# A mixer-and-experts layer: x1 held in weight buffers, the last stage's multiplications shared with GpSimd, and the scan summed relative to chunk middles

## The diff under test

In the recurrence, VectorE first reduces the first half of each chunk of logarithms to one number, subtracts that number from the chunk's first element, and then runs the sums, so that they come out relative to the middle; the subtraction over the whole tile goes. The clamp of the exponents goes as well: the exponentials are bounded by exp(80) in the same operation that multiplies them with queries and keys, and f - 1 is made on ScalarE. Most of x1 (16 of 18 tiles, two to a load) and the three rows (two gates and the final norm) are loaded during the last expert, x1 into the ring and into weight buffers which that expert doesn't use. In the last stage GpSimd multiplies the odd tiles by the gate row, and there are four buffers in place of three.

```diff
+                        nc.scalar.activation(km[r][:], f_in[r][:, u], ACT.Copy, bias=-1.0)
...
                 def sums(j, u):
                     s = j * 2 + u
                     for r in range(2):
                         dve.wait_ge(g_ready[r], s + 1)
-                        nc.vector.tensor_tensor_scan(rev(r, cum[r]), rev(r, reset[r]), rev(r, g[r]), 0.0, ALU.mult, ALU.add)
+                        c = chunks(g[r])
+                        half = c[:, :, :, 0:16] if r == 0 else c[:, :, ::-1, 16:32]
+                        nc.vector.tensor_reduce(mids[:, r], half, AX.X, ALU.add)
+                    dve.drain()
+                    for r in range(2):
+                        nc.vector.tensor_tensor(at(g[r], FIRST[r], r), at(g[r], FIRST[r], r), mids[:, r], ALU.subtract)
+                    dve.drain()
+                    for r in range(2):
+                        dve.wait_ge(e_ready[r], s + 1)
+                        nc.vector.tensor_tensor_scan(rev(r, ex[r]), rev(r, reset[r]), rev(r, g[r]), 0.0, ALU.mult, ALU.add
+                                                     ).then_inc(cum_ready[r], 1)
                     dve.drain()
                 def exponents(j, u):
                     s = j * 2 + u
-                    for r in range(2):
-                        dve.wait_ge(e_ready[r], s + 1)
-                        mid = cum[r][:].rearrange("p (n c) -> p n c", c=CHUNK)[:, :, MID[r]]
-                        nc.vector.tensor_tensor(per_chunk(ex[r][:]), per_chunk(cum[r][:]), wide(mid), ALU.subtract)
                     if not isinstance(s, int) or s:
                         dve.wait_ge(fac_ready, s)
                     for r in range(2):
-                        nc.vector.tensor_tensor(lm[:, r], at(cum[r], LAST[r], r), at(cum[r], MID[r], r), ALU.subtract)
-                        nc.vector.tensor_copy(ends[:, r], at(cum[r], LAST[r], r))
-                    dve.drain()
-                    for r in range(2):
-                        nc.vector.tensor_scalar(ex[r][:], ex[r][:], 80.0, -80.0, ALU.min, ALU.max).then_inc(cum_ready[r], 1)
+                        nc.vector.tensor_copy(lm[:, r], at(ex[r], LAST[r], r))
+                    dve.drain()
+                    nc.vector.tensor_tensor(ends[:], mids[:], lm[:], ALU.add)
                     X = cross(sx)
+                    for r in range(2):
+                        nc.vector.tensor_tensor(X[:, r, :, 0:7:3], mids[:, r, :, 1:CPT], lm[:, r, :, 0:3], ALU.add)
+                    dve.drain()
                     nc.vector.tensor_tensor_scan(sx[:, IN:IN + 32], head0[:], ends[:].rearrange("p r h c -> p (r h c)"), 0.0, ALU.mult, ALU.add)
-                    for r in range(2):
-                        nc.vector.tensor_tensor(X[:, r, :, 0:7:3], at(cum[r], MID[r], r, 1, CPT), lm[:, r, :, 0:3], ALU.add)
                     dve.drain()
                     nc.vector.tensor_tensor(sx[:, QS:QS + 32], sx[:, IN:IN + 32], lm[:].rearrange("p r h c -> p (r h c)"), ALU.subtract)
...
-                        nc.vector.tensor_tensor(qt[r][:], q_in[r][:, u], e1[r][:], ALU.mult)
-                        nc.vector.scalar_tensor_tensor(kt[r][:], f_in[r][:, u], 1.0, e2[r][:], ALU.subtract, ALU.mult
-                                                       ).then_inc(qk_ready[r], 1)
+                        nc.vector.scalar_tensor_tensor(qt[r][:], e1[r][:], MOST, q_in[r][:, u], ALU.min, ALU.mult)
+                        nc.vector.scalar_tensor_tensor(kt[r][:], e2[r][:], MOST, km[r][:], ALU.min, ALU.mult).then_inc(qk_ready[r], 1)
...
+                for v in range(2):
+                    sp.dma_start(keep["g2"][:, v], mrows[v, 3].partition_broadcast(P)).then_inc(held_in, 16)
+                sp.dma_start(keep["fn"][:], io["final_norm"].partition_broadcast(P)).then_inc(held_in, 16)
+                for i in range(HELD // 2):
+                    sp.wait_ge(wl_ready, E * CHUNKS + min(i, RING - 1) + 1)
+                    sp.dma_start(x1_pair(keep, i), io["x1"][bass.ts(i, 2 * P), :].rearrange("(c p) d -> p c d", p=P)).then_inc(held_in, 16)
+                sp.wait_ge(held_in, 16 * (3 + HELD // 2))
...
+HELD = 16
+def x1_pair(keep, i):
+    if i < RING:
+        return keep["raw"][:, i].rearrange("p (c d) -> p c d", c=2)
+    t = keep["w1a_h" if i < RING + 2 else "w1a_l"][:, 0].rearrange("p k h n -> p (k h n)").bitcast(F32)
+    return t[:, i % 2 * 2 * D:i % 2 * 2 * D + 2 * D].rearrange("p (c d) -> p c d", c=2)
...
-        BUF = 3
-        r, x1 = sb("c_r", [P, BUF, D]), sb("c_x1", [P, BUF, D])
+        BUF = 4
+        r, x1 = sb("c_r", [P, BUF, D]), sb("c_x1", [P, NT - HELD, D])
         y, o = sb("c_y", [P, BUF, D]), sb("c_o", [P, BUF, D])
-        g2, fn, junk = sb("c_g2", [P, 2, D]), sb("c_fn", [P, D]), sb("c_junk", [P, D])
+        g2, fn, junk = keep["g2"], keep["fn"], sb("c_junk", [P, D])
...
-                    u = t % BUF
-                    sp.dma_start(r[:, u], io["ffn"][t * P:(t + 1) * P, :]).then_inc(r_in[u], 16)
-                    sp.dma_start(x1[:, u], io["x1"][t * P:(t + 1) * P, :]).then_inc(r_in[u], 16)
-                load(0)
-                for dst, src in ((g2[:, 0], mrows[0, 3].partition_broadcast(P)), (g2[:, 1], mrows[1, 3].partition_broadcast(P)),
-                                 (fn[:], io["final_norm"].partition_broadcast(P))):
-                    sp.dma_start(dst, src).then_inc(rows_in, 16)
-                for t in range(1, BUF):
+                    sp.dma_start(r[:, t % BUF], io["ffn"][t * P:(t + 1) * P, :]).then_inc(r_in[t % BUF], 16)
+                for t in range(BUF):
                     load(t)
+                sp.dma_start(x1[:], io["x1"][HELD * P:T, :].rearrange("(c p) d -> p c d", p=P)).then_inc(x1_in, 16)
...
+                def scaled(t):
+                    pool.wait_ge(r_in[t % BUF], 16 * (t // BUF) + 16)
+                    if t >= BUF:
+                        pool.wait_ge(o_r, t - BUF + 1)
+                    nc.gpsimd.tensor_tensor(y[:, t % BUF], r[:, t % BUF], g2[:, rows_of(t)], ALU.mult).then_inc(m_r, 1)
                 nc.gpsimd.memset(mhalf[:], -0.5)
                 pool.drain()
+                scaled(1)
                 for t in range(NT):
                     u = t % BUF
                     pool.wait_ge(ss_r, t + 1)
                     nc.gpsimd.tensor_scalar(ms[:, u:u + 1], ss[:, u:u + 1], 1.0 / D, EPS, ALU.mult, ALU.add).then_inc(ms_r, 1)
                     pool.wait_ge(ms_r, t + 1)
                     nc.gpsimd.tensor_tensor(rstd[:, u:u + 1], ms[:, u:u + 1], mhalf[:], ALU.pow).then_inc(rstd_r, 1)
+                    if t % 2 == 0 and t + 3 < NT:
+                        scaled(t + 3)
...
-                    u, v = t % BUF, 0 if t < CTX // P else 1
-                    dve.wait_ge(r_in[u], 32 * (t // BUF) + 32)
-                    if t == 0:
-                        dve.wait_ge(rows_in, 48)
-                    nc.vector.tensor_tensor(y[:, u], r[:, u], g2[:, v], ALU.mult)
-                    dve.drain()
-                    nc.vector.tensor_tensor(y[:, u], y[:, u], x1[:, u], ALU.add).then_inc(y_r, 1)
+                    u = t % BUF
+                    if t % 2:
+                        dve.wait_ge(m_r, t // 2 + 1)
+                    else:
+                        dve.wait_ge(r_in[u], 16 * (t // BUF) + 16)
+                        nc.vector.tensor_tensor(y[:, u], r[:, u], g2[:, rows_of(t)], ALU.mult)
+                        dve.drain()
+                    if t == HELD:
+                        dve.wait_ge(x1_in, 16)
+                    held = x1_pair(keep, t // 2)[:, t % 2] if t < HELD else x1[:, t - HELD]
+                    nc.vector.tensor_tensor(y[:, u], y[:, u], held, ALU.add).then_inc(y_r, 1)
```

More of the change, by code:

```diff
@@ L23 @@
+import math
 from contextlib import ExitStack
@@ L642, in stage_scan @@
         f_in, q_in, v_in = sb("s_f", [P, 2, W]), sb("s_q", [P, 2, W]), sb("s_v", [P, 2, W])
-        g, cum, ex = sb("s_g", [P, W]), sb("s_cum", [P, W]), sb("s_ex", [P, W])
+        g, km, ex = sb("s_g", [P, W]), sb("s_km", [P, W]), sb("s_ex", [P, W])
         e1, e2 = sb("s_e1", [P, W]), sb("s_e2", [P, W])
@@ L650, in stage_scan @@
         lm, head0 = one("s_lm", [P, 2, HEADS, CPT]), one("s_head0", [P, 32])
-        ends = one("s_ends", [P, 2, HEADS, CPT])
+        ends, mids = one("s_ends", [P, 2, HEADS, CPT]), one("s_mids", [P, 2, HEADS, CPT])
         NX = 7
@@ L672, in stage_scan @@
         o_all = keep["o_all"]
-        MID, LAST = (15, 16), (31, 0)
+        MOST = math.exp(80.0)
+        FIRST, LAST = (0, 31), (31, 0)
         place = lambda r, c: c if r == 0 else CPT - 1 - c
         chunks = lambda t: t[:].rearrange("p (h c i) -> p h c i", h=HEADS, i=CHUNK)
-        per_chunk = lambda t: t.rearrange("p (n c) -> p n c", c=CHUNK)
-        wide = lambda t: t.unsqueeze(2).to_broadcast([P, 16, CHUNK])
         def at(t, pos, r, c0=0, c1=CPT):
@@ L858, in exponents @@
                     for r in range(2):
```

(29 more changed lines are left out.)

## What the kernel has to compute

```python
def gla_chunk_scan(q, k, v, g, s0):       # per chunk of CHUNK = 32 tokens, 4 heads of 128
    ...
    def step(S, inp):
        qc, kc, vc, gc = inp
        cum = jnp.cumsum(gc, axis=2)
        diff = cum[:, :, :, None, :] - cum[:, :, None, :, :]
        decay = jnp.exp(jnp.where(lower, diff, -jnp.inf))
        scores = jnp.einsum('bhtk,bhtsk,bhsk->bhts', qc, decay, kc)
        o = (jnp.einsum('bhts,bhsv->bhtv', scores, vc)
             + jnp.einsum('bhtk,bhkv->bhtv', qc * jnp.exp(cum), S))
        last = cum[:, :, -1:, :]
        S = (jnp.exp(last[:, :, 0, :])[..., None] * S
             + jnp.einsum('bhsk,bhsv->bhkv', kc * jnp.exp(last - cum), vc))
        return S, o
...
    x = x + gate2 * moe_ffn(h2, ...)      # top 4 of 32 experts, three 1024x1024 matrices each
...
y = rms_norm(x, final_norm)
```

## Baseline

| what | value |
|---|---|
| median of three runs | 4908.99 us (4899.35 to 4914.68) |
| the profiled execution | 4907.05 us, span 4905.4 us |
| busy: TensorE, VectorE, ScalarE, GpSimd | 4390.3, 2502.3, 1917.3, 1065.0 us |
| 1122 to 1420 us (298 us, recurrence): busy TensorE, VectorE, ScalarE, GpSimd | 206.13, 290.63, 145.67, 200.94 us |
| 4820 to 4905 us (85 us, last stage): busy VectorE, ScalarE, GpSimd; DMA share | 65.14, 20.70, 40.14 us; 0.93 |
| first load of the last stage issued at | 4819.21 us |
| last VectorE operation starts at | 4900.45 us |

### One profiled run, no edit

How to read it: one execution, slowest core, us unless ns; L and a number is a source line. 1 busy time by engine, 2 the same in 40 slices (tenths; PEclk the granted TensorE clock), 3 DMA queues, 4 the chain that set the end, 5 groups by cost and what they waited for, 6 DMA issues and landing times. The chain is left out here.

```text
span 4905.4 us, 99094 instructions
## 1 busy us (share of the span) xinstructions
PE 4390.3 (90%) x38679; PEld 2832.2 (58%) x38680; DVE 2502.3 (51%) x3140; ACT 1917.3 (39%) x2234; POOL 1065.0 (22%) x1067
## 2 busy tenths in 40 slices
PE   6999999985653999678999999999999999999992
PEld 3445555435652666355666666666666666666661
DVE  5361000008974556556453646665467646445645
ACT  6121222214443212325453545554466545444542
POOL 1000000005650100012222222222223223222223
PEclk7999999997876999689999999999999999999996
DMA  7211211213326443337453645766477647445636
GB/s 284 72 70 70 79 69 74 83 48 113 90 76 183 143 134 122 147 125 240 141 179 99 232 150 192 257 219 206 138 244 254 238 139 244 139 139 161 222 107 250
DMA packets 260231, 756.94 MB, mean 154 GB/s; under 512 B 40096, under 2 KB 125152, under 8 KB 206912
## 3 DMA queue, kind: packets, MB, share of 16 engines
q1 hardware_dynamic: 209056, 595.27, 34.0%
q0 software_dynamic: 48512, 151.28, 12.1%
q10 hardware_dynamic: 2592, 9.44, 0.5%
HBM read 623.50 MB, written 132.42 MB: 154 GB/s over the span
## 5 line engine op out<-in xcount | busy, mean ns | idle before, releaser
L2039 PE MATMUL e_pg<-e_w1a_h,e_xT 128*64 128x512 f16 x5088 | 797.7, 380 | 37.7 <-ACT e_xT L1912 29.3
L2039 PE MATMUL e_po<-e_w2h,e_aT 128*64 128x512 f16 x5088 | 796.9, 380 | 10.9 <-ACT e_aT L1908 10.9
L2039 PE MATMUL e_pg<-e_w1b_h,e_xT 128*64 128x512 f16 x5088 | 795.5, 379 | 0.0
L1868 POOL DMA_INDIRECT ffn<-e_out,e_dcur x159 | 335.4, 2109 | 1143.9 <-ACT e_out L1919 838.6
L596 PE MATMUL p_acc<-hT_hi,p_wh 128*128 128x512 f16 (+1 forms) x1440 | 516.5, 359 | 9.5 <-DVE p_wl L487 9.5
L2039 PE MATMUL e_pg<-e_w1a_l,e_xT 128*64 128x512 f16 x2544 | 522.0, 380 | 0.0
L2039 PE MATMUL e_po<-e_w2l,e_aT 128*64 128x512 f16 x2544 | 521.6, 380 | 0.0
L2039 PE MATMUL e_pg<-e_w1b_l,e_xT 128*64 128x512 f16 x2544 | 521.0, 379 | 0.0
L597 PE MATMUL p_acc<-hT_lo,p_wh 128*128 128x512 f16 (+1 forms) x1440 | 516.5, 359 | 0.0
L598 PE MATMUL p_acc<-hT_hi,p_wl 128*128 128x512 f16 (+1 forms) x1440 | 516.5, 359 | 0.0
L2039 PEld LDWEIGHTS e_pg<-e_w1a_h,e_xT 128*64 128x64 f16 x5088 | 353.7, 110 | 241.1 <-issue 54.3
(11 more groups left out here) (310 smaller groups left out, 7115.7 us busy)
## 6 DMA issues: line engine op xcount, KB each, us to landing
e_raw<-w_gate_up SPq DMA_DIRECT2D x256, 1024.0 KB, 7.0
e_raw<-w_down SPq DMA_DIRECT2D x128, 1024.0 KB, 7.6
proj<-p_ob POOLq DMA_DIRECT2D x32, 1152.0 KB, 4.6
m_w<-w_ada SPq DMA_DIRECT2D x12, 2048.0 KB, 12.2
p_raw<-w_in SPq DMA_DIRECT2D x36, 512.0 KB, 4.1
g_sg<-proj SPq DMA_DIRECT2D x9, 2048.0 KB, 11.5
e_bias<-b_gate_up SPq DMA_DIRECT2D x64, 256.0 KB
n_x<-x SPq DMA_DIRECT2D x18, 512.0 KB, 12.4
```

The lines of the kernel that those rows point to most:

```text
L1868: pool.indirect_dma_start(ffn_rows, bass.IndirectOffsetOnAxis(ap=dcur[:], axis=0), out[:], None, compute_op=ALU.add).then_inc(out_done, 16)
L2039: mm = nc.tensor.matmul(to[HALF[h]], stationary(q), w(h), start=on, stop=off)
```

## Forecast, written ahead of the run

The prediction took VectorE, working without gaps, to bound the recurrence, with a separate limit in the last stage. It summed 4909 - 52 (recurrence) - 4 (early loads) - 3 (last loop) + 2 (delayed gathers) = 4852 us, range 4832 to 4880.

## On the chip

The edit saved 0.54% of the run time.

The changed kernel takes 4880.82 us (median of five runs, 4872.81 to 4884.74) against 4905.35 us for the kernel before in five runs beside it: a ratio of 0.9946, 95% interval 0.993 to 0.9961. That is 24.5 us saved where 57 were forecast. The profiled execution spans 4883.1 us against 4905.4 us.

The account below looks back on a forecast made before the run.

Parts of the forecast that it names:

- the 52 us forecast: Recurrence stage: net 2.9 us less of a 17.2 us step, 52 us over 18 steps.
- the early loads: Start of the last stage: with rows and most of x1 resident, 4 us saved of an 11 us wait.
- VectorE bounds the recurrence: Recurrence: VectorE works without gaps, 17.19 us a step; time taken out there shortens the stage until another loop binds.
- ScalarE's two added copies: Recurrence: ScalarE's extra copies take about 1.2 us a step, expected off the path.
- What leaves VectorE: Recurrence: subtraction of the middle and clamp go, 1.26 and 0.79 us each, two of each, 4.1 us a step.
- The two reductions: Recurrence: added reductions over half the elements, 0.35 us each, estimated from the rate of the removed passes.
- What comes in: Recurrence: two reductions at 0.35 us each, about 0.5 us for a small addition and a drain; small subtractions only change places.
- lost in the last expert: Last expert: loading 9.5 MB during it can delay gathers, 2 us lost.
- The last loop: Last stage: one 1.2 us pass of each two leaves VectorE, from 7.79 us for two tiles; 3 us gained overall.
- a queue on GpSimd: Last stage: GpSimd's multiplication stands ahead of the next tile's small operations, for which VectorE already waits 0.44 us.
- the other side that it named: Recurrence step stays 17.2 us, GpSimd slows last stage 2 us a pair, loads stall last expert: 4927 us; slower, 0.02.
- faster by over 0.3%: Whole kernel: faster by over 0.3% with chance 0.92, within 0.3% with 0.06, slower with 0.02.

## Looking back

### Why the prediction missed

The main cause of the outcome is the recurrence stage, 29.3 us shorter in the traces; a run with that part alone was 30 us faster by its ratio. It gave little more than half of the 52 us forecast, because VectorE, which sets that stage's pace, got part of the time back as waits for GpSimd. In the last stage such waits turned a small expected gain into a loss of 9.2 us between the two traces, which the early loads (7.7 us) just failed to pay. These three (29.3 + 7.7 - 9.2) make 27.8 us; the medians differ by 24.5 us, and stretches of unchanged code alone differ by 5 us between the traces.

- That VectorE bounds the recurrence, and would go on doing so: right. It has next to no gaps in the new step of 15.4 us, and with 1.6 us of its waiting taken away (GpSimd's last scalings shortened) the step fell at once to 13.81 us. ScalarE's two added copies, forecast as harmless, were: between 1130 and 1385 us VectorE waited 0.3 us for ScalarE.
- What leaves VectorE, forecast as 4.1 us a step: right, 4.08 us. The two reductions, forecast as 0.7 us from the rate of the removed passes, took 0.81. That rate doesn't give 0.7 us: half of 1.26 and of 0.79 us is 0.63 and 0.40 us for each. That the figure came close is in part luck.
- What comes in, forecast as 1.2 us a step in all: this step failed. It was 2.29 us. The new work itself was cheaper than forecast, 0.63 us net of small operations that went. The term that failed is one that the prediction put at nothing without a reason: it took the operations that stay at their old lengths, and they grew by 1.66 us a step. The lengths of VectorE's operations depend on what GpSimd runs beside them. The two subtractions that were taken out, 128x512, took 2.56 us in a step but 1.29 us in the stage's first step, before GpSimd had begun: half of their time had been waiting. With them gone, the operations behind them moved up beside GpSimd's work and did the waiting: two additions of 32 and 8 columns grew from 0.19 and 0.17 to 0.93 and 1.07 us, and the running sums from 3.22 to 3.79 us a step. Others among the small operations became shorter, so that these grew by 1.09 us together. For the two additions the cause is shown: with the GpSimd operations next to them cut short they took 0.19 and 0.20 us. For the running sums no run isolates it, but the trace bears it out: in the stage's first step, without GpSimd, the two took 2.34 us, and 3.62 us in later steps beside it. Net 1.79 us a step, not 2.9, over 18 steps about 32 us, not 52.
- The early loads, forecast as 4 us saved and 2 us lost in the last expert: the first, given without a working, was mis-sized; the second did not show. The wait at the start of the last stage fell from 10.98 to 3.32 us, 7.7 us. From the expert stage's first load to the last stage's it took 2690.4 us before and 2690.6 us after, and 2695 to 2707 us in three other executions with the same expert work, so that 2 us either way can't be seen.
- The last loop, forecast to gain 3 us: wrong in direction. The prediction saw that GpSimd is slow and stands ahead of the small operations, and priced a queue on GpSimd; the other side that it named, a last stage slower by 2 us for two tiles, came half true with 1.05 us. What cost was VectorE's own norm. It is released by the same small operation behind which GpSimd starts its multiplication; GpSimd starts 0.07 us earlier, and the norm, with its two inputs in SBUF, takes 3.36 in place of 1.28 us. That outweighs the 1.29 us of the multiplication moved away: 8.84 us for two tiles in place of 7.79. With the multiplications back on VectorE alone the pair took 7.79 us again and the stage 9.5 us less. The rows that told it stood in the trace of the kernel before: GpSimd's two 128x512 passes took 5.02 us beside busy VectorE, the last two of the same shape in a step 2.07 us, and the same two passes 2.98 us at the end of the stage, with VectorE nearly idle. Most of the difference is waiting, and in the other order VectorE has it.

The Trainium skill, "SBUF — State Buffer", section "Summary: rules for kernel authors", says that when VectorE has two SBUF inputs while a GpSimd instruction reads SBUF, the second to issue "fully blocks" until the first is done. The traces of the last stage agree: the norm that started 0.07 us behind the multiplication ended 1.08 us after its end, and with the multiplication cut in two it waited for one half only, 2.28 us in place of 3.36.

The range, 4832 to 4880 us, was too narrow at its upper end: it allowed that a size was off, not that both stages would pay for the same kind of wait. The forecast "faster by over 0.3%" came true, as the ratio of 0.9946 shows, with about half of the saving.

### What to carry to other kernels

Work moved from VectorE to GpSimd isn't beside VectorE when both read two tiles from SBUF: look at what VectorE runs at the moment GpSimd's operation starts, and price it as a wait of up to the whole GpSimd instruction. When an operation that is long by waiting is taken out, its waiting passes to the operation that takes its place, so price the removal at the length that the same shape has elsewhere in the trace (0.68 us here, not 1.3). In the stage's first step, without GpSimd, subtraction and clamp together took 1.90 us of VectorE's time and not 4.08; less the 0.63 us of new work that is 1.27 us a step, an estimate on the low side of the 1.79 us measured, where the full lengths less 0.63 us give 3.45 us. Expect also small operations to be the ones that grow. A change made of several parts is worth running part by part: this one with its multiplications left on VectorE had a ratio of 0.9926 rather than 0.9946; the intervals of the two overlap, and it is the last stage, 78.2 us rather than 87.7 us, that shows the gain.

### What the runs showed of the hardware that was not expected

- An addition on 8 columns can take 1.07 us on VectorE, where it takes 0.17 us with no GpSimd operation in its way: it ended 0.03 us after the GpSimd operation of 128x512 beside it, which takes 1.05 us.
- It isn't only operations with two inputs that are long beside GpSimd. The clamp has one input, and two of 128x512 took 0.76 us before GpSimd had begun and 1.68 us in a later step. No run isolates why.
- The two engines alternate. With GpSimd's multiplication in two instructions, VectorE had its turn between them, the second half took 2.25 in place of about 1.2 us, and VectorE's next two-input operation took 2.28 in place of 1.21 us. Shorter GpSimd instructions shortened each wait but gave more of them, 9.09 us a pair against 8.84.
- GpSimd takes 2.34 us to multiply a tile of 128x1024 by another, where VectorE takes 1.22 us, when neither waits for the other.
